# An attention step's three products on TensorE: values, scores, transposes in place of values, transposes, scores

## The edit

In `attend` of TensorE's program the score products of unit s are issued ahead of the transposes of unit s-2, and no longer behind them. Nothing else changes: not the instructions, their waits, the buffers, or the order on the other engines.

```diff
             def attend(s):
                 if 0 <= s - 3:
                     values(s - 3)
+                if s < NU:
+                    scores(s)
                 if 0 <= s - 2 < NU:
                     turn(s - 2)
-                if s < NU:
-                    scores(s)
```

## The computation

```python
mod = c_act @ w_ada[l] + b_ada[l]
shift, scale, gate = jnp.split(mod, 3, axis=-1)
h = rms_norm(x, norm_g[l]) * (1.0 + scale[:, None, :]) + shift[:, None, :]
z = h @ w_in[l]
q, k, v, g_attn, u, v_s, g_sgu = jnp.split(z, splits, axis=-1)
attn = sliding_window_sink_attention(q, k, v, attn_sinks[l]) * jax.nn.silu(g_attn)
sgu = chunked_spatial_gating(u, v_s, ...) * jax.nn.silu(g_sgu)
y = jnp.concatenate([attn, sgu], axis=-1) @ w_out[l]
x = x + gate[:, None, :] * y
# attention, in blocks of 128 queries against 256 keys:
scores = jnp.einsum('bnqhgd,bnshd->bnhgqs', qb, k_ext) * scale      # banded, window 128
probs = jax.nn.softmax(jnp.concatenate([scores, sink], axis=-1), axis=-1)[..., :-1]
out = jnp.einsum('bnhgqs,bnshd->bnqhgd', probs, v_ext)
```

## The kernel as it stood

| what | value |
| --- | --- |
| time before, median of 2 runs | 557.3 us (557.14 to 557.46) |
| the profiled execution's own time | 556.76 us |
| span of its slowest core (core 4) | 555.2 us |
| spans of the 8 cores | 550.9 to 555.2 us |
| TensorE busy | 489.4 us, 88% |
| VectorE busy | 280.3 us, 50% |
| ScalarE busy | 187.4 us, 34% |
| GpSimd busy | 133.7 us, 24% |
| TensorE's part of the chain that ended last | 65% |
| TensorE busy between 234 and 287 us, 287 and 345 us | 52.26 of 53 us, 57.37 of 58 us |
| TensorE busy between 345 and 402 us, 402 and 475 us | 55.90 of 57 us, 71.08 of 73 us |
| granted clock in these four stretches | 1.00 |
| waits that ended a pause of TensorE, 234 to 475 us | issue 2.3 us, VectorE 0.6 us and 0.4 us, GpSimd 0.5 us |

### Profiler output for the unedited kernel

The page is one execution under the profiler, slowest core; times in us unless marked ns, Lnnn a source line. Parts: engine busy times, 40 slices in busy tenths (PEclk is TensorE's granted clock), DMA queues, the critical chain, the costliest instruction groups (busy, mean ns, idle before and its releaser), DMA issues.

```text
span 555.2 us, 9080 instructions; the slowest of 8 cores (550.9 to 555.2 us)
## 1 busy us (share of the span) xinstructions
PE 489.4 (88%) x2906; PEld 236.3 (43%) x2954; DVE 280.3 (50%) x530; ACT 187.4 (34%) x538; POOL 133.7 (24%) x151
## 2 busy tenths in 40 slices
PE   0337699779999997999999999999999999899992
PEld 0334444334444465544444444444444444444442
DVE  1333315545100125645655766667668746765554
ACT  0556250012000015065652334355454443122122
POOL 5121500001000023101000110302002635577663
PEclk9999699989999999999999999999999999999998
DMA  8999999999999999999997786095999940553313
GB/s 226 225 262 206 161 154 155 157 179 155 167 156 155 161 141 143 162 146 158 154 161 104 89 121 98 2 145 75 189 158 228 178 169 2 231 224 153 151 77 152
DMA packets 55714, 85.13 MB, mean 153 GB/s; under 512 B 1482, under 2 KB 45666, under 8 KB 52468
## 3 DMA queue, kind: packets, MB, share of 16 engines
q0 software_dynamic: 49840, 55.61, 72.3%
q1 hardware_dynamic: 4500, 27.84, 14.1%
q10 hardware_dynamic: 1328, 1.09, 0.8%
HBM read 131.69 MB, written 8.45 MB: 252 GB/s over the span
## 4 chain that ended last, share of the span: by engine, by line
PE 65%; DMA 19%; DVE 6%; issue 5%; ACT 2%; POOL 1%; another core or an unknown queue 1%; ACTq 0%; DVEq 0%; POOLq 0%; SPq 0%
PE pp L972 63%; DMA ring<-w_in 8%; DMA vn<-w_ada 6%; DMA aT<-x 4%; DMA hTa<-ln_g 2%; PE pp L1100 2%; DVE tnha L680 1%; ACT atta L623 1%; DVE aT L677 1%; ACT tnha L642 1%; DVE pp L813 1%; ACT vn L536 1%; DVE sb_nmax L821 1%; DVE mrow L680 0%
## 5 line engine op out<-in xcount | busy, mean ns | idle before, releaser
L972 PE MATMUL pp<-hTa,ring 128*128 128x512 bf16 x747 | 172.0, 385 | 7.5 <-DMA ring<-w_in 3.5
L972 PEld LDWEIGHTS pp<-hTa,ring 128*128 128x128 bf16 x768 | 74.2, 99 | 98.6 <-issue 17.4
L972 PE MATMUL pp<-ring,aT 128*128 128x512 bf16 (+1 forms) x515 | 112.0, 372 | 3.0 <-DVE mrow L680 1.3
L972 PEld LDWEIGHTS pp<-ring,aT 128*128 128x128 bf16 x528 | 50.6, 98 | 59.8 <-issue 4.6
L614 ACT ACTIVATE atta<-atta,sb_rden 128x128 bf16<-128x128 bf16 x128 | 40.9, 390 | 91.3 <-DVE sb_rden L828 91.3
L972 PE MATMUL pp<-ring,hTa 128*128 128x512 bf16 x249 | 56.3, 379 | 0.7 <-issue 0.5
L623 ACT ACTIVATE atta<-pp,sb_nmax 128x129 bf16<-128x129 f32 x128 | 45.4, 370 | 30.7 <-DVE sb_nmax L821 30.7
L508 POOL TENSOR_TENSOR hTa<-hTa 128x512 f32<-128x512 f32 x31 | 51.1, 1669 | 14.1 <-DMA hTa<-x 10.4
L658 ACT ACTIVATE cacta<-hTa 128x512 bf16<-128x512 f32 (+1 forms) x32 | 20.0, 624 | 64.7 <-POOL hTa L508 64.4
L972 PEld LDWEIGHTS pp<-ring,hTa 128*128 128x128 bf16 x256 | 24.2, 98 | 30.6 <-issue 2.8
L671 DVE TENSOR_TENSOR hTa<-pp,gatea 128x512 f32<-128x512 f32 (+1 forms) x33 | 21.8, 669 | 20.8 <-PE pp L972 17.0
(11 more groups left out here) (154 smaller groups left out, 523.3 us busy)
## 6 DMA issues: line engine op xcount, KB each, us to landing
ring<-w_ada POOLq DMA_DIRECT2D x9, 2048.0 KB, 43.4
ring<-w_in POOLq DMA_DIRECT2D x5, 2048.0 KB, 45.4
aT<-x SPq DMA_DIRECT2D x8, 1024.0 KB, 11.9
ring<-w_out POOLq DMA_DIRECT2D x4, 2048.0 KB, 29.5
hTa<-x SPq DMA_DIRECT2D x8, 1024.0 KB, 5.9
y<-hTa SPq DMA_DIRECT2D x7, 1024.0 KB, 3.9
vn<-w_ada POOLq DMA_DIRECT2D x3, 2048.0 KB, 53.8
ring<-w_in POOLq DMA_DIRECT2D x4, 1024.0 KB, 58.2
```

The lines of the kernel that those rows point to most:

```text
L972: return e.matmul(out, lhsT=lhs, rhs=rhs, start=start, stop=stop)
```

## A guess before measuring

TensorE was taken to bound the kernel where the steps lie, between 234 and 475 us. Thirty steps at 0.10 us less gave -3.0 us, less about 0.5 us of gain for waits: 554.8 us, between 553.2 and 557.2 us.

## Timing with the edit

The kernel needs nearly the same time, 0.41% less.

The changed kernel takes 555.23 us (median of 40 runs) where the kernel before takes 557.61 us (39 runs). The ratio is 0.9959, with a 95% interval of 0.9947 to 0.997. That is 2.3 us less (1.7 to 3.0 us): faster, by some 0.4%.

The account below looks back on a forecast made before the run.

Parts of the forecast that it names:

- the 0.23 us of transposes that the projection follows: TensorE's four transposes in a step: 0.23 us when the projection follows directly with the same shape, against 0.33 us before.
- values to scores costs what the other passages do: TensorE's new order in a step: with this passage costing what today's changes do, 0.35 + 0.32 + 0.23 = 0.90 us.
- The sum of -3.0 us, from 30 steps at 0.10 us,: TensorE's attention steps: three shape changes instead of four save 0.10 us in each of 30 steps, -3.0 us in all.
- The term for waits: Scores coming up about 0.33 us earlier must wait for the previous unit's exponentials; about half a microsecond of gain lost.
- 0.43 us is just enough: In a tight step exponentials ended 0.43 us before the scores, claimed just enough for scores about 0.33 us earlier.
- The strongest way to the other side: In some twenty closely spaced steps scores wait for exponentials and transposes add 0.23 us: +4.6 us, about 562 us.

## Afterwards

### Why the prediction was right, and where a term was off

**The main cause: one change of the array's shape fewer in a step.** The kernel became faster because TensorE, which bounds the stretch with the attention steps (from the first scores to the last values), lost 0.1 us less in most of them. The projection's products and the transposes use the array whole, the values 64 of its columns, the scores 64 of its rows. Each passage from one shape to another took 0.10 to 0.12 us beyond the columns. With the transposes between values and scores a step had four such passages, with them next to the projection three. The step went from 1.00 to 0.90 us, all of it in the transposes (0.33 to 0.24 us from start to start). With the transposes put first, again three passages but the scores late, the stretch took 244.9 us, against 247.1 before and 245.1 in the changed kernel. With the scores split around the transposes, five passages and the same work, it took 250.1 us. With the old order, but score products over all 128 rows (which adds up the scores of two heads), the transposes took 0.24 us though scores still followed. The Trainium skill, page "TensorEngine Tiling (Array Packing)", section Key Properties, says that changing the tiling mode drains TensorE. The runs agree that each change costs, 0.10 to 0.12 us a time. The traces add what happens to the weight loads. In every kernel here, wherever the shape changes between two blocks of a step, the first load of the new shape starts 2 to 5 ns ahead of its first product in the median case; between blocks of one shape it starts a product ahead, some 55 ns before the projection behind transposes. Whether the tenth is the emptying of the array, the load that is not fetched ahead, or both was not taken apart.

**The forecast of 554.8 us** (553.2 to 557.2) against 555.23 us measured: the direction, the place and the mechanism of the gain were right. The total came within half a microsecond, but the stretch gained 2.0 us and not the 2.5 forecast; the other 0.3 us of the measured 2.3 lie in the rest of the kernel, within its scatter, and are luck. The forecast took the 0.23 us of transposes that the projection follows from late steps without scores, and assumed that values to scores costs what the other passages do. It did: 0.34 us of values, as before, and 0.32 us of scores, whether the projection or the transposes follow.

**The sum of -3.0 us, from 30 steps at 0.10 us,** counted one step too many. Step 2 (they count from 0) has transposes and scores but no values yet, and either order has two changes of shape in it. That leaves 29 steps, at 0.107 us each 3.1 us; the round 0.10 hid the slip.

**The term for waits was mis-sized.** The forecast took off about 0.5 us for scores that come up before the previous unit's exponentials have ended. In the traces of the changed kernel the stretch gained 2.0 us of the 3.1, so 1.1 us went. In five steps (9, 18, 22, 26, 27) the scores waited 0.15, 0.27, 0.13, 0.18 and 0.11 us beyond the values' 0.34, together 0.8 us, and step 2's scores about 0.1 us. Steps 17 and 28, whose pitch did not change at all, lost another 0.2 us: there TensorE waits for VectorE or GpSimd at a later place, and such a wait grows by what is saved ahead of it (0.6 to 0.7 us and 0.5 to 0.6 us in the profile). Step 32 gave 0.1 us back.

**The reading behind that term: "0.43 us is just enough".** The forecast compared the 0.43 us between the exponentials' end and the scores in one tight step with the 0.33 us by which the scores move up. That very step (step 9) waited 0.15 us in the changed kernel. Two things were left out. Scores that wait start 0.14 us after the exponentials' end, in each of the six steps where they waited (medians of the eight cores), so this much must be left over: 0.33 and 0.14 are already more than 0.43. And where the step before has gained its tenth, the step itself comes 0.11 us earlier, while the exponentials may end when they did. Together 0.33 + 0.14 + 0.11 = 0.58 us were needed. In the kernel before, six steps of those numbered 2 to 31 had less: 0.25, 0.43, 0.21, 0.43, 0.39 and 0.38 us in steps 2, 9, 18, 22, 26 and 27. These are the six that waited. The next one, step 17 with 0.59 us, just escaped.

**The strongest way to the other side,** +4.6 us if some twenty tight steps waited for exponentials, came about in small: six steps, and none longer than 0.27 us. In the other steps the exponentials had ended in time for the new place.

**Taking the waits away did not give their time back.** With the transposes first, the scores stand nearly where they stood at first and hardly wait for exponentials, and 244.1 us were expected. It took 244.9: most of what was missing was lost at other waits. Of the two three-passage orders neither is shown to be better (0.9959 and 0.9967, with intervals that overlap), and moving a saved tenth past one wait only showed the next.

### What to carry to other kernels

Where TensorE is the limit and small products of different shapes are put in between large ones, order the blocks so that equal shapes touch: each change of shape that goes is worth a tenth of a microsecond here, without an instruction less. Count the changes in every kind of step, the first and last ones too. A tenth saved reaches the end only up to the next place where the engine waits for another, so look for the steps with the least slack and take their part off. When a block is moved up and waits for another engine, compare its slack with the way it moves, plus the time from the other engine's end to its start (0.14 us here), plus what the steps ahead of it have gained.

### What the runs showed of the hardware

The price of a change of shape is nearly the same for whichever pair of shapes, whole array to 64 columns, 64 columns to 64 rows, 64 rows to whole: 0.10 to 0.12 us (0.12 behind the values, if their 512 columns take the 0.22 us of other products), and it adds up one by one from three to five changes in a step. It shows as nothing in the idle times, since the modelled ends of the matmuls (0.39 to 0.41 us for blocks that yield after 0.32 to 0.35) cover it; only the starts show it. The four 64-row score products take 0.32 us with one change in it, over 128 rows 0.44 us without one: so two 64-row products do run side by side and halve the columns' time, from 0.44 to about 0.22 us, but for a block of four the change on the way in and the one on the way out (0.21 us together) take all of that back.
